# Eight tokens' 0/1 rows: one broadcast compare replaced by eight compares with a per-partition scalar

### What does this kernel compute?

```python
def peer(h, wq, k1, k2, u, v):
    ...
    expert = (jnp.take_along_axis(i1, top_c // PEER_TOPK, axis=-1) * PEER_N_KEYS
              + jnp.take_along_axis(i2, top_c % PEER_TOPK, axis=-1))
    gate = jax.nn.softmax(top_s, axis=-1)
    ...
        act = jax.nn.gelu(jnp.einsum("pd,ped->pe", xb, jnp.take(u, eb, axis=0)), approximate=False)
        return jnp.einsum("pe,ped->pd", (gb * act).astype(v.dtype), jnp.take(v, eb, axis=0))
```

### Which lines change?

The one VectorE compare that makes the rows of eight tokens, with the key numbers broadcast over tokens and the tokens' indices broadcast over keys as its two operands, becomes eight compares of 128 columns, one for a token, with that token's index as a scalar for each partition. The semaphore is raised by the last of the eight. The columns are made as before.

```diff
                 first = FEW + g * G
-                V.tensor_tensor(rows[:, b], iota[:].unsqueeze(1).to_broadcast([P, G, NKEY]),
-                                selt[:, 0, first:first + G].unsqueeze(2).to_broadcast([P, G, NKEY]), ALU.is_equal).then_inc(rows_done, 1)
+                for t in range(G):
+                    one = slice(first + t, first + t + 1)
+                    last = V.tensor_scalar(rows[:, b, t, :], iota[:], selt[:, 0, one], None, ALU.is_equal)
+                last.then_inc(rows_done, 1)
                 for t in range(G):
                     one = slice(first + t, first + t + 1)
                     last = V.tensor_scalar(cols[:, b, t, :], iota[:], selt[:, 1, one], selt[:, 2, one], ALU.is_equal, ALU.mult)
```

### Where does the old version spend its time?

How to read it: one execution, slowest core, us unless ns; L and a number is a source line. 1 busy time by engine, 2 the same in 40 slices (tenths; PEclk the granted TensorE clock), 3 DMA queues, 4 the chain that set the end, 5 groups by cost and what they waited for, 6 DMA issues and landing times. The chain is left out here.

```text
span 3746.2 us, 46716 instructions
## 1 busy us (share of the span) xinstructions
PE 3568.6 (95%) x18068; PEld 3086.4 (82%) x18068; DVE 2356.7 (63%) x3934; ACT 1525.1 (41%) x2054; POOL 1025.7 (27%) x678
## 2 busy tenths in 40 slices
PE   7999999979999999999999999999999998699998
PEld 6888777768888889999999999987778887678886
DVE  6655544445469998777657777666565576856354
ACT  5555554445342224444533333335443224434232
POOL 1222222127137775555411111110020014311002
PEclk9999999989999999999999999999999999999999
DMA  5111111036336675677599999861123332132331
GB/s 187 51 51 51 37 51 51 23 133 215 107 103 229 236 242 183 257 261 266 205 332 310 306 312 310 299 214 49 55 91 102 96 96 54 37 98 85 101 96 62
DMA packets 245131, 566.25 MB, mean 151 GB/s; under 512 B 91648, under 2 KB 133904, under 8 KB 242736
## 3 DMA queue, kind: packets, MB, share of 16 engines
q1 hardware_dynamic: 203968, 396.31, 32.9%
q0 software_dynamic: 37440, 135.32, 10.2%
q10 hardware_dynamic: 3504, 31.65, 2.1%
HBM read 497.36 MB, written 60.82 MB: 149 GB/s over the span
## 5 line engine op out<-in xcount | busy, mean ns | idle before, releaser
L1398 PE MATMUL peer_banks<-peer_h_parts,peer_w_parts 128*128 128x448 f32 (+1 forms) x3456 | 735.7, 372 | 11.4 <-POOL peer_w_parts L1679 5.6
L1398 PEld LDWEIGHTS peer_banks<-peer_h_parts,peer_w_parts 128*128 128x128 f32 x3456 | 647.3, 189 | 79.9 <-POOL peer_w_parts L1679 14.2
L1398 PE MATMUL peer_banks<-peer_act_parts,peer_w_parts 128*128 128x448 f32 x3072 | 624.7, 365 | 1.0 <-DVE peer_act_parts L2118 0.8
L1398 PEld LDWEIGHTS peer_banks<-peer_act_parts,peer_w_parts 128*128 128x128 f32 x3072 | 576.4, 188 | 47.1 <-DVE peer_w_parts L2123 1.7
L1851 ACT ACTIVATE peer_w_parts<-slots 128x1024 fp32r<-128x1024 f32 x272 | 287.1, 1056 | 430.0 <-PE peer_banks L1398 415.6
L1398 PE MATMUL ffn_ps<-h_parts,ffn_w_parts 128*128 128x512 f32 x1920 | 441.4, 392 | 18.2 <-DVE h_parts L2736 10.9
L1679 POOL TENSOR_TENSOR peer_w_parts<-slots,peer_w_parts 128x1024 fp32r<-128x1024 f32 x142 | 351.8, 2478 | 337.8 <-ACT peer_w_parts L1851 337.3
L1398 PEld LDWEIGHTS ffn_ps<-h_parts,ffn_w_parts 128*128 128x128 f32 x1920 | 363.1, 189 | 95.1 <-DVE ffn_w_parts L2574 15.5
L1398 PE MATMUL ffn_ps<-ffn_hidden,ffn_w_parts 128*128 128x512 f32 x1920 | 438.1, 390 | 1.5 <-DVE ffn_hidden L2643 1.5
L1398 PEld LDWEIGHTS ffn_ps<-ffn_hidden,ffn_w_parts 128*128 128x128 f32 x1920 | 360.3, 188 | 77.7 <-issue 3.1
L2420 ACT ACTIVATE ffn_w_parts<-slots 128x1024 fp32r<-128x1024 f32 x160 | 168.6, 1056 | 311.9 <-PE ffn_ps L1398 304.5
(11 more groups left out here) (589 smaller groups left out, 5631.3 us busy)
## 6 DMA issues: line engine op xcount, KB each, us to landing
slots<-in_peer_u SPq DMA_DIRECT2D x128, 512.0 KB, 3.6
slots<-in_peer_v SPq DMA_DIRECT2D x128, 512.0 KB, 4.9
slots<-in_mlp_w SPq DMA_DIRECT2D x128, 512.0 KB, 3.5
peer_slab<-in_w_mod POOLq DMA_DIRECT2D x96, 512.0 KB, 5.6
peer_acts<-h SPq DMA_DIRECT2D x128, 224.0 KB, 4.2
peer_gates<-peer_slab ACTq DMA_DIRECT2D x16, 1792.0 KB, 15.4
peer_slab<-peer_acts SPq DMA_DIRECT2D x128, 224.0 KB, 5.1
peer_slab<-peer_gates SPq DMA_DIRECT2D x128, 224.0 KB, 5.5
```

What stands on the lines that cost most here:

```text
L1398: last = nc.tensor.matmul(out, w(a, k), x(b, k), start=start and k == ks[0] and n == 0, stop=stop and k == ks[-1] and n == 2)
```

### How long did it take before?

| what | value |
|---|---|
| time, median of 3 runs | 3754.81 us (3748.21 to 3764.75) |
| span of the profiled execution | 3746.2 us (its own time is not listed apart from the three) |
| busy in the whole span | TensorE 95%, VectorE 63%, ScalarE 41%, GpSimd 27% |
| busy from 1530 to 1640 us, of 110 us | TensorE 109.77, VectorE 88.94, ScalarE 54.73, GpSimd 58.08 us |
| wide compare L2079, 56 times | 136.0 us in all; 1208 ns at least, 3242 median, 3580 at most |
| small compares L2083, 448 times | 156.1 us in all; 327 ns at least, 335 median, 3167 at most |
| waits of VectorE before L2079, for TensorE | 38.1 us in 13 waits, the longest 12.3 us |
| waits of TensorE for VectorE in the stage | 0.4 us |

### What did the forecast say?

TensorE was taken to bound the gate stage, VectorE close behind. About 8 us of waiting per block, 32 us in four, less 10 us, gave plus 22 to 24 us: 3778 us, range 3757 to 3796.

### What happened to the run time?

About level: a run takes 0.48% more time than it did.

The changed kernel takes 3778.20 us (median of 9 runs, 3766.69 to 3786.22), the kernel before 3763.41 us in 9 runs (3747.16 to 3765.41). The ratio is 1.0048, with a 95% interval of 1.0031 to 1.0065: slower by 0.48%, some 18 us; the two medians themselves lie 14.8 us apart. The profiled execution took 3769.27 us, with a span of 3767.3 us; it is 21.1 us longer than the span of before.

What follows compares the result with a forecast made beforehand.

Steps and rivals of the forecast that it cites:

- the price of a group: Gate stage, VectorE: eight small row compares instead of one wide compare cost each of 56 groups 0.92 us more.
- the prediction's own sum: Gate stage, per block: twelve times 0.92 is 11.0 us, less 1.75 idle and 1.2 spare, about 8 us TensorE wait.
- the discount: Gate stage: GpSimd's subtraction, coming earlier against VectorE's work, falls partly on additions of few rows; 10 us off.
- The strongest counter-case: Gate stage: nearly all additions of few rows slide under GpSimd's subtraction, 10 us a block; 8 us vanish, time stays 3755 us.

### Why was the prediction right, and where its sum was off?

**The main cause.** The change makes the rows of a group dearer for VectorE: eight compares of 128 columns take 1.56 us where the wide compare took 1.14. Over the twelve groups that VectorE makes in one go in a block that is 5 us, and in the kernel before its last columns were ready only about 1.1 us before TensorE wanted them. VectorE's run of twelve groups now takes 78.7 us instead of 74.2, so it is late, and TensorE idles 3.93, 3.94 and 3.80 us before the last gate of blocks 2, 3 and 4, and the gate stage grows from 419.2 to 435.7 us. With the columns' second operation, the multiplication by the gates, left out, so that a group costs VectorE no more than before the change at the same number of instructions, the kernel took 3752.0 us against 3752.5 us of before; with a second operation added to the rows it took 1.07%, some 40 us, more than before.

**Right:** that TensorE sets the end, that VectorE was so close behind it that a small addition becomes a wait, and where the wait would stand, at the end of a block (it foresaw it in all four; the first block has none there: VectorE idled 3.3 us in it before, in waits of 0.44, 1.31, 0.26 and 1.25 us, and only 0.16 us of that is left). In the same way, that GpSimd's subtraction goes on holding VectorE up: the wide compare was stretched from 1.21 to 3.29 us by it, the one-operation compares now from 1.65 to 3.66. The Trainium skill, in "SBUF — State Buffer", section "Who interferes with whom", says that a VectorE instruction with two inputs in SBUF, or one in a two-port mode, and a GpSimd instruction that reads SBUF exclude each other and that the later one stands still for all of the other's time. The trace agrees in the length: the holds in the second block are 1.6 to 2.3 us long, the subtraction 2.4; in which mode the small compares ran it does not show.

**Off, the price of a group.** The prediction took 0.92 us for the addition, because it took the new compares to cost what the column compares beside them cost. Those do two operations with two scalars, the new ones one: 2.06 against 1.56 us for eight. The addition is 0.42 us, less than half. With that price alone put right, the prediction's own sum (twelve groups, less 1.75 us of idling and 1.2 us to spare) gives 2.1 us in a block, 8 us in four, which is less than the ten that it then took off: no loss.

**Off, the discount.** Ten us were taken off because TensorE's lag was to slide the subtraction under the additions of few rows. Some of that happened in the first half of the second block (four additions lie 0.5 to 0.7 us under a subtraction), but the longer block also met one subtraction more, twelve in place of eleven, and the holds add up to 24.5 us where they were 23.5. So nothing was won by it. Of the 1.75 us of idling that the prediction counted as slack in that block, 0.95 us stayed. The strongest counter-case rested on the same sliding and fell with it.

**Missing, the clock.** After the first two of the three gaps the granted clock was at 0.50, the lower of its two levels (1.2 of 2.4 GHz), for about 3 and 5 us; sixteen gate matmuls then took 3.05 and 3.76 us in place of 1.95. With matmuls put into those gaps the clock stayed at 1.00 and the stage was 3.2 us shorter, though VectorE was as late.

**The sum that holds:** the four blocks of the gate stage grew by 1.3, 4.7, 6.8 and 3.8 us, 16.6 in all (16.5 by the rounded starts). The waits at the ends of the last three make 11.7 us of it (3.93 + 3.94 + 3.80); the first block has only small waits; what is left, 0.8 us in the second block and 2.8 in the third, falls where the clock was low, and filling the gaps gave 0.4 and 3.0 us back there. That the forecast of 22 to 24 us came near the measured 18 is luck in its size: a price more than twice too high was set against a discount that did not come and a clock cost that was left out. At the price that it assumed, TensorE's gates wait 32.1 us, as much as the prediction had (32) before its discount, though 13.1 of them in the first block; and the kernel loses 40 us.

**What stays open:** the spans differ by 21.1 us, of which the stage explains 16.5; it also begins 2.4 us later, of which 0.6 is a longer wait of the first gate for its columns, and the remaining 2.2 us come after it. Runs of one kernel spread over 20 us, so these were not followed.

### What carries over to other kernels?

Take the price of a small instruction from a row of the same form, with as many operations and scalars; a neighbour that looks alike cost 30% more here (2.06 against 1.56 us for eight). When one engine feeds another that is never idle, add up the feeder's work from one point where it waited to the deadline that comes next, with the holds by its neighbour in it: a spare of 1 us in 75 is used up by 0.1 us in a group. And look for the deadline behind the first: moving one up tile of a block ahead of its last gate took the waits away at the block ends, but the first down tile then waited 8.4 us, for the read-back of the gate table.

### What did the runs show of the hardware that was not expected?

- The second operation of a compare, with its own scalar for each partition, is not free: eight compares of 128 x 128 took 2.06 us with it and 1.56 without, in the same kernel; the same columns without it took 1.57. Whether a constant in place of the second scalar would cost as much was not tried.
- Gaps of nearly the same length (3.93, 3.94 and 3.80 us) cost the clock twice and spared it once. With the up tile moved, a gap of 3.02 us was followed by a granted clock of 0.66 and sixteen gate matmuls that took 2.93 us; with rows of two operations, a gap of 3.13 us by 1.00 and 2.02 us, and gaps of 5.3 to 5.5 us four times out of four by 0.50 and gate matmuls of twice the usual time (3.75 against 1.95 us). The Trainium skill, in "TensorE: Matmul & The Clock Gate", section "What's actually happening", says that the slow clock is the resting state and that work releases it. The traces agree where the clock fell, with 0.50 after an empty gap and 1.00 after the same gap filled; which of the shorter gaps lower it they do not tell.
